# Loading x by halves, and another split of the modulation blocks over the first feed-forward's rounds

## The diff under test

The front loads x in two halves of 512 columns: the first half, then blocks 1 to 3, the first weight chunk, the second half of x, and blocks 4 to 7. The second half of x is transposed between the products of group 0's first chunk, and the first group's products have a function of their own. The later blocks are split 21, 24 and 19 over the rounds; since 21 is no multiple of eight, a quad can be summed in two parts that two fold matmuls add. While the rounds run, the sync engine asks for a new chunk when the chunk that held its buffer is due, not one chunk ahead. Small setups of VectorE and ScalarE (page rows, the forget gate's rounding, the halving of the gates) move behind round 0's input half. In the second sub-layer ScalarE copies the later norms' vectors before the last group's second rounding, not after that group's gate.

```diff
 def ada_after():
-    plan, i = {(0, 0, 1): (4, 5), (0, 0, 2): (6, 7)}, FIRST
+    plan = {(0, 0, 1): (4, 5), (0, 0, 2): (6, 7)}
+    i = FIRST
     for g in range(FG):
-        steps = {0: (4, 5, 6), 10: (0, 1, 2, 4)}.get(g, (0, 1, 2, 3, 4, 5, 6) if g < ROUNDS[0][1] else (0, 1, 2, 4, 5, 6))
-        for step in steps:
+        for step in {0: (4, 5, 6), 8: (0, 1, 2, 3, 4, 5, 6), 9: (0, 1, 2, 3, 4, 5, 6), 10: (0, 1, 2, 4, 5)}.get(g, (0, 1, 2, 4, 5, 6)):
             plan[(g, step // 4, step % 4)] = (i,)
             i += 1
...
             def w_refill(c):
-                while next_w[0] < FREE_FROM + 6 and (WIDE_FROM if next_w[0] == NEW_SLOT else before_in_slot(next_w[0])) <= c + 1:
+                ahead = 0 if c < WIDE_FROM - 1 else 1
+                while next_w[0] < FREE_FROM + 6 and (WIDE_FROM if next_w[0] == NEW_SLOT else before_in_slot(next_w[0])) <= c + ahead:
                     load_chunk()
...
-            for j in range(TT):
-                sp.dma_start(x[:, j, :], a["x_in"][j * 128:(j + 1) * 128, :]).then_inc(ev(f"x_in{j}"), 16)
+            def load_x(half):
+                w = slice(512 * half, 512 * half + 512)
+                for j in range(TT):
+                    sp.dma_start(x[:, j, w], a["x_in"][j * 128:(j + 1) * 128, w]).then_inc(ev("x_rest" if half else f"x_in{j}"), 16)
+            load_x(0)
+            for i in range(1, 4):
+                ada_load()
             load_chunk()
-            for i in range(1, FIRST):
+            load_x(1)
+            for i in range(4, FIRST):
                 ada_load()
             load_chunk()
             for i in range(ADA_RING):
                 ada_load()
+            load_chunk()
             ada_bias_load(1)
-            load_chunk()
...
             def fold(quad):
-                pe.wait_ge(ev("sums_copied"), quad + 2)
-                pe.matmul(ps[:, fold_bank(quad), :], cst("fold"), ada_sums[:, :], start=True, stop=True).then_inc(ev("folded"), 1)
+                n = parts_of(quad)
+                pe.wait_ge(ev("sums_copied"), STAGES + n[-1] + 1)
+                mm = pe.matmul(ps[:, fold_bank(quad), :], cst("fold"), ada_sums[:, :], start=True, stop=len(n) == 1)
+                if len(n) > 1:
+                    mm = pe.matmul(ps[:, fold_bank(quad), :], cst("fold"), ada_part[:, :], start=False, stop=True)
+                mm.then_inc(ev("folded"), 1)
...
+            def first_products(q):
+                c = AT["in", 0, 0, q]
+                pe.wait_ge(ev("hi_done"), c + 1)
+                w = lambda u, width: (w_hi[cut_set(c)][:, u:u + width], w_lo[cut_set(c)][:, u:u + width])
+                tiles = range(4 * q, 4 * q + 4)
+                for k, col in enumerate((0, 256, 128, 384)):
+                    into = ps[:, 4 + k, :]
+                    if k == 0:
+                        for t in tiles:
+                            pe.wait_ge(ev("h_hi"), t + 1)
+                            pe.matmul(into, w(t % 4 * 512, 128)[0], big_hi[0][:, t, :], start=t == 0, stop=False)
+                        pe.wait_ge(ev("lo_dve"), c + 1)
+                        for t in tiles:
+                            pe.matmul(into, w(t % 4 * 512, 128)[1], big_hi[0][:, t, :], start=False, stop=False)
+                        for t in tiles:
+                            pe.wait_ge(ev("h_lo"), t + 1)
+                            mm = pe.matmul(into, w(t % 4 * 512, 128)[0], big_lo[0][:, t, :], start=False, stop=t == KT - 1)
+                    else:
+                        for t in tiles:
+                            mm = parts(into, w(t % 4 * 512 + col, 128), (big_hi[0][:, t, :], big_lo[0][:, t, :]), t == 0, t == KT - 1)
+                            if (q, k, t) == (0, 3, 1):
+                                first_turn(1)
...
+                    if q == 0 and k < 2:
+                        pe.wait_ge(*((ev("x_right"), 2) if k else (ev("x_rest"), 16 * TT)))
+                        turn_x(2 * k, 1, 2)
+                        turn_x(2 * k + 1, 1, 0)
+                    for i in ADA_AFTER.get((0, q, k), ()):
+                        ada(i)
+            first_products(0)
+            first_products(1)
...
             scale_first(0)
+            cut_until(0)
+            low_first(0)
+            x_right()
+            scale_first(1)
             cut_until(1)
...
-            scale_first(1)
+            low_first(1)
...
+                    if name == "gr" and q == 0:
+                        act.wait_ge(ev("vectors_turned"), 2)
+                        act.wait_ge(ev("qr_roped"), 1)
+                        act.activation(vectors[:, :], ps[:, 3, 0:256], ACT.Identity).then_inc(ev("vectors_made"), 1)
...
                 elif name == "gr":
                     act.wait_ge(ev("w_used"), c + 1)
                     act.activation(gate_r[:, :], ps[0:ROWS, 2, :], ACT.Silu).then_inc(ev("gr_made"), 1)
-                    act.wait_ge(ev("vectors_turned"), 2)
-                    act.wait_ge(ev("qr_roped"), 1)
-                    act.activation(vectors[:, :], ps[:, 3, 0:256], ACT.Identity).then_inc(ev("vectors_made"), 1)
```

More of the change, by code:

```diff
@@ L62 @@
 QUADS = ADA_ITEMS // KT
-CUT_ADA = ()
+STAGES = FIRST // 4
 RAW_RING = 4
@@ L165, in ada_used_after, with round_of, sums_plan, sums_after @@
 def ada_used_after(g, step):
[L167 to L174, removed]
+    return max([FIRST] + [i + 1 for (h, q, k), items in ADA_AFTER.items() for i in items if i >= FIRST and (h, 4 * q + k) <= (g, step)])
+def round_of(g):
+    return [r for r, (g0, g1) in enumerate(ROUNDS) if g0 <= g < g1][0]
+def sums_plan():
+    ends = {}
+    for (g, q, k), items in ADA_AFTER.items():
+        for i in items:
+            if i >= FIRST:
+                ends[(i // KT, round_of(g))] = (g, 4 * q + k, i)
+    return [(quad, r, g, step, i) for (quad, r), (g, step, i) in ends.items()]
+SUMS = sums_plan()
+ROUND_OF_ADA = {i: round_of(g) for (g, q, k), items in ADA_AFTER.items() for i in items}
+def sums_after(g, step):
+    return [n for n, (_, _, h, at, _) in enumerate(SUMS) if (h, at) == (g, step)]
+def closes(n):
+    return SUMS[n][4] % KT == KT - 1
+def parts_of(quad):
+    return [n for n, v in enumerate(SUMS) if v[0] == quad]
 def out_tiles(n):
@@ L216 @@
 NCONST = const_layout()
-NFIRST = CONST["sel_first"][1]
+NFIRST = CONST["fold"][1]
 def core_tables(core):
@@ L404, in build_step @@
         cond_act = put("cond_act", [128, KT, 32], R_HTS)
[L405 to L409, removed]
+        ada_sums, mod_rows, ada_bias, ada_part = (put(t, [128, 512], R_T + KB8 + u * 2048) for u, t in enumerate((
+            "ada_sums", "mod_rows", "ada_bias", "ada_part")))
         first_ada = [*ada_w, *(put(f"ada_w{3 + s}", [128, 4, 512], R_G + s * KB8) for s in range(4)), put("ada_w7", [128, 4, 512], R_GATE)]
@@ L659, in _ @@
                         for k in range(4):
-                            if fold_after(g, q, k) is not None:
-                                store_quad(fold_after(g, q, k))
+                            for n in sums_after(g, 4 * q + k - 1):
+                                if closes(n):
+                                    store_quad(SUMS[n][0])
                             for i in ADA_AFTER.get((g, q, k), ()):
@@ L803, in ada @@
                 into = ps[:, ada_bank(i), :]
[L804 to L812, removed]
-                else:
[L814 to L817, removed]
+                if i < FIRST:
+                    first, last = i % 4 == 0, i % 4 == 3
+                else:
+                    first, last = i % KT == 0 or ROUND_OF_ADA[i - 1] < ROUND_OF_ADA[i], i in [v[4] for v in SUMS]
+                    if first:
+                        pe.wait_ge(ev("sums_copied"), STAGES + parts_of(i // KT - 2)[-1] + 1 if i // KT > 2 else STAGES)
@@ L818, in ada, with first_turn @@
+                pe.wait_ge(*ada_landed(i))
+                for u in range(4):
+                    mm = pe.matmul(into[32 * u:32 * u + 32, :], cond_act[:, 2 * (i % 4) + u // 2 if i < FIRST else i % KT, :],
+                                   (first_ada[i] if i < FIRST else ada_w[i % ADA_RING])[:, u, :], start=first, stop=last)
                 mm.then_inc(ev("ada_used"), 1)
-            def first_turn(half):
-                pe.wait_ge(ev("sums_copied"), half + 1)
+            def first_turn(stage):
+                pe.wait_ge(ev("sums_copied"), stage + 1)
@@ L833, in turn_tile, with turn_x @@
+                mm.then_inc(ev("folded"), 1)
+            def turn_x(j, half, bank):
+                for t in range(4):
+                    mm = pe.transpose(ps[:, bank, t * 128:(t + 1) * 128], x[:, j, (4 * half + t) * 128:(4 * half + t + 1) * 128], ident)
+                mm.then_inc(ev("turned"), 1)
             def turn_tile(n, j, bank):
                 for half in range(2):
-                    if n:
-                        pe.wait_ge(ev("normed"), j + 1)
+                    pe.wait_ge(ev("normed"), j + 1)
@@ L853, in _ @@
             first_turn(0)
+            def first_products(q):
```

(147 more changed lines are left out.)

70 lines of the change are left out of this document (12 added, 58 removed).

## The computation

```python
mods = (jax.nn.silu(c) @ w_ada[l] + b_ada[l]).reshape(B, 1, N_MOD, D_MODEL)   # per layer
sh, sc, g = mods[:, :, 0], mods[:, :, 1], mods[:, :, 2]
f = _swiglu(x * (1.0 + sc) + sh, w_ffn_in[l, 0], w_ffn_out[l, 0])
x = _layernorm(DEEPNORM_ALPHA * x + 0.5 * g * f, ln_g[l, 0], ln_b[l, 0])
# then a mixer (attention and retention heads, or a short convolution) with mods 3 to 5,
# and a second swiglu with mods 6 to 8, each closed by the same kind of norm
```

## Where the time went without the edit

| what | before |
|---|---|
| time, median of 3 runs | 1122.94 us (1122.51 to 1123.31) |
| profiled execution: its time, its span | 1125.21 us, 1122.8 us |
| spans of the 8 cores | 1114.6 to 1122.8 us |
| TensorE busy | 1039.6 us (93%) |
| VectorE busy | 618.7 us (55%) |
| ScalarE busy | 447.3 us (40%) |
| DMA, mean rate | 244 GB/s |
| chain that ended last: TensorE, VectorE, DMA, ScalarE | 77%, 9%, 5%, 4% |

### Profiler output for the unedited kernel

The page is one execution under the profiler, slowest core; times in us unless marked ns, Lnnn a source line. Parts: engine busy times, 40 slices in busy tenths (PEclk is TensorE's granted clock), DMA queues, the critical chain, the costliest instruction groups (busy, mean ns, idle before and its releaser), DMA issues.

```text
span 1122.8 us, 11729 instructions; the slowest of 8 cores (1114.6 to 1122.8 us)
## 1 busy us (share of the span) xinstructions
PE 1039.6 (93%) x4797; PEld 679.5 (61%) x4797; DVE 618.7 (55%) x649; ACT 447.3 (40%) x456; POOL 22.1 (2%) x36
## 2 busy tenths in 40 slices
PE   3889899999999999997999799989999999978995
PEld 2546457866667766686887347756655665545663
DVE  1332122332222522355443567389999999989986
ACT  2222112112222221237224531157776776646773
POOL 0000000000000000000000200000000000000000
PEclk9799899999999999998999865699999999989998
DMA  9989976367785278463223724589999999999970
GB/s 268 336 276 331 293 252 232 113 228 287 289 290 210 75 299 294 169 177 122 104 84 103 264 112 150 184 279 323 327 345 328 344 337 335 325 342 308 339 280 11
DMA packets 42088, 274.14 MB, mean 244 GB/s; under 512 B 6300, under 2 KB 7004, under 8 KB 10804
## 3 DMA queue, kind: packets, MB, share of 16 engines
q1 hardware_dynamic: 39796, 260.76, 68.1%
q0 software_dynamic: 2240, 12.63, 3.5%
HBM read 271.93 MB, written 1.44 MB: 243 GB/s over the span
## 4 chain that ended last, share of the span: by engine, by line
PE 77%; DVE 9%; DMA 5%; ACT 4%; issue 2%; SPq 1%; DVEq 0%; ACTq 0%
PE ps L792 63%; PE ps L816 6%; DMA ada_w<-w_ada 5%; DVE w_lo L1585 3%; ACT w_hi L1251 2%; PE ps L1080 1%; PE ps L1155 1%; PE ps L1104 1%; PE ps L1108 1%; PE ps L831 1%; DVE x L2000 1%; DVE stats L2001 1%; PE ps L1121 1%; PE ps L1036 1%; PE ps L1130 0%
## 5 line engine op out<-in xcount | busy, mean ns | idle before, releaser
L1585 DVE TENSOR_TENSOR w_lo<-raw,w_hi 128x2048 fp32r<-128x2048 f32 x162 | 370.3, 2291 | 264.3 <-ACT w_hi L1251 263.6
L1251 ACT ACTIVATE w_hi<-raw 128x2048 fp32r<-128x2048 f32 x166 | 317.4, 1913 | 303.0 <-PE ps L792 271.2
L792 PE MATMUL ps<-w_hi,h_hi 128*68 128x512 f32 (+1 forms) x416 | 164.9, 396 | 7.5 <-DVE w_lo L1585 6.6
L792 PE MATMUL ps<-w_hi,h_lo 128*68 128x512 f32 (+1 forms) x416 | 163.8, 394 | 0.0
L792 PE MATMUL ps<-w_lo,h_hi 128*68 128x512 f32 (+1 forms) x416 | 163.4, 393 | 0.0
L792 PE MATMUL ps<-h_hi,w_hi 128*128 128x512 f32 x376 | 156.3, 416 | 0.0
L792 PE MATMUL ps<-h_hi,w_lo 128*128 128x512 f32 x376 | 147.7, 393 | 0.0
L792 PE MATMUL ps<-h_lo,w_hi 128*128 128x512 f32 x376 | 147.6, 393 | 0.0
L792 PEld LDWEIGHTS ps<-h_hi,w_hi 128*128 128x128 f32 x376 | 71.3, 190 | 70.8 <-issue 58.1
L816 PE MATMUL ps<-ada_w,cond_act 128*32 128x512 f32 x576 | 82.4, 649 | 28.1 <-DMA ada_w<-w_ada 28.1
L792 PEld LDWEIGHTS ps<-w_hi,h_hi 128*68 128x68 f32 (+1 forms) x416 | 62.6, 151 | 38.8 <-DVE w_lo L1585 7.3
(11 more groups left out here) (303 smaller groups left out, 989.3 us busy)
## 6 DMA issues: line engine op xcount, KB each, us to landing
raw<-w_all SPq DMA_DIRECT2D x166, 1024.0 KB, 13.6
ada_w<-w_ada SPq DMA_DIRECT2D x72, 1024.0 KB, 9.2
x<-x_in SPq DMA_DIRECT2D x4, 512.0 KB, 10.6
ada_bias<-b_ada SPq DMA_DIRECT2D x8, 256.0 KB, 4.8
m_lng<-ln_g POOLq DMA_DIRECT2D x5, 272.0 KB, 6.5
m_lnb<-ln_b POOLq DMA_DIRECT2D x5, 272.0 KB, 10.3
m_gate<-mods POOLq DMA_DIRECT2D x5, 264.0 KB, 5.5
decay<-t_decay SPq DMA_DIRECT2D x1, 1088.0 KB, 8.8
```

Of the source, the lines that this page charges most:

```text
L792: mm = pe.matmul(into, l, r, start=first and step == 0, stop=final and step == 2)
L1251: act.activation(w_hi[cut][:, :], raw[slot][:, :], ACT.Identity).then_inc(ev("hi_done"), 1)
L1585: dve.tensor_tensor(w_lo[cut][:, :], raw[slot][:, :], w_hi[cut][:, :].bitcast(F32), ALU.subtract).then_inc(ev("lo_dve"), 1)
```

## On the chip

The edit cost 1.4% of the run time.

The changed kernel took 1138.88 us (median of 4, 1134.87 to 1154.74) against 1122.72 us before: a ratio of 1.0145, 95% interval 1.012 to 1.0169. It is slower by 1.45%. The profiled execution took 1139.44 us, with a span of 1137.3 us.

The account below looks back on a forecast made before the run. Through round 0's input half the order and rate of loads were taken as the bound, then TensorE working without a wait until round 2's input half ends. 3 + 12 + 3 - 3 - 1 = 14 us gave 1109 us, range 1102 to 1118.

Parts of the forecast that it names:

- from the output half on nothing absorbs the gain: After round 0's input half: the gain won in front, summed to 14 us, was to reach the end undiminished.
- The strongest other way that the prediction named: Round 0 stays DMA-bound at 282 GB/s, gains 3 us; round 2 waits 9 us plus 3: 1132 us; slower overall 0.06.
- Half of x and a chunk less ahead of the first vectors, 3 us of 6 kept at modulation block 8: Front: 2 MB less to load before the first vectors saves 6 us at 336 GB/s; 3 kept before block 8.
- 12 of 16 us of stalls and cold clock come back in round 0: Round 0's input half: about 16 us are stalls and cold clock; 12 us of them were expected back.
- the 18 us of the sum (3 + 12 + 3): Lead by round 0's output half: front 3 us, stalls and cold clock 12, three blocks moved out 3.
- the two stated causes: Round 0's 12 us: waiting for a cut one chunk older, and six blocks per group instead of seven.
- Three blocks leave round 0 and return in round 2, at 3 us each way, and 1 us for stalls and split sums: Rounds 0 and 2: 3 us gained, 3 us returned, 1 us lost; two round 2 groups carry seven blocks.
- The moved copy of the vectors at zero: Second sub-layer: ScalarE's earlier copy of the vectors was expected to change the time by zero.

## Looking back

### Why the prediction was wrong

The prediction was 1109 us, from 1102 to 1118, with a chance of 0.90 for faster; the kernel took 1138.88 us and was slower by 1.45%.

**The main cause of the outcome.** The change takes away TensorE's waits for modulation blocks, which had differed from core to core (from 30 to 230 us they came to 6.7 to 12.3 us before, and to none after), and so brings the two cores of a pair (0/1, 2/3, 4/5, 6/7) into step: they reach the same products within a us or two of each other. A pair that restarts dense products in step is often held at a granted TensorE clock of 0.81, mostly for 100 to 160 us at a time. The distance between the spans of a pair fell from 4.8 us (median before) to 1.5 us, and the share of pairs held rose from 12 of 128 to 24 of 80. As the slowest core sets the time, one held pair of the four is enough. A held core did 535 matmuls in 135 us where an undisturbed one did 598, and its span was 26 us longer, though the clocks of the two had risen to 1.00 only about 0.5 us apart at 707 us. With the odd cores alone made 7.9 us late by extra matmuls the changed kernel took 1119.65 us and 2 of 40 pairs were held; with the same work given to both cores of two pairs it took 1161.43 us and 11 of 16 were. The step that failed was "from the output half on nothing absorbs the gain", said of what follows round 0: it took TensorE's speed behind the front as given, while that speed depends on what the neighbouring core does at the same moment. The strongest other way that the prediction named, a front still bound by the DMA with added loads in round 2 (1132 us), did not happen either; its time is near the measured one by accident.

**Without held pairs the gain was smaller than forecast, and in part another one.** Where no pair was held, the changed kernel took 1113.3 to 1114.9 us, and the kernel before 1121.0 to 1125.5 us: about 9 us of the 14 forecast. ScalarE's moved copy of the vectors, booked at zero, was worth 5.6 us alone, so an estimate of 3 us is left for the whole front, if the two add up. That these times lie within the range of 1102 to 1118 us is therefore partly luck. On the slowest core of before, core 2, the span fell by 11.8 us. The terms, on that core:

- *Half of x and a chunk less ahead of the first vectors, 3 us of 6 kept at modulation block 8, the first block of the rounds.* Wrong in sign. The first product starts almost 6 us earlier (30.83 against 36.51 us), but block 8 came at 61.63 us, not 59.33. The second half of the front runs through more work of VectorE, scaling and the chunk's rounding, ahead of the second products.
- *12 of 16 us of stalls and cold clock come back in round 0.* Right in kind and too small: the output half started 18.6 us earlier (162.8 against 181.45 us) although the front had lost 2.3. Of these 20.9 us 3 are the three blocks moved out, so all of the 16 us came back or a little more. No wait for a block is left of 12.3 us. That the lead at this point met the 18 us of the sum (3 + 12 + 3) is luck: two errors cancel. Of the two stated causes one was not needed: with 24 blocks in round 0 again and all else changed there was no wait for a block either.
- *Three blocks leave round 0 and return in round 2, at 3 us each way, and 1 us for stalls and split sums.* The give-back was mis-sized: of the lead of 18.6 us 14.2 us were left at round 1's output half and 6.8 us after round 2, where the sum had 14. The setups that moved behind round 0 delay its drain (a wait of 1.9 us, and a product at a granted clock of 0.50 to 0.67 that takes 4.54 instead of 2.95 us). In round 2 it is the three blocks (3 us), more folds, and a longer wait for the last sums (1.9 against 1.4 us) with a fall of the clock to 0.73 behind it.
- *The moved copy of the vectors at zero.* Wrong. TensorE had waited 4.3 us for that copy in the second sub-layer; alone in the kernel before it gave 5.6 us (1122.65 to 1117.04 us). The prediction gave no reason for the zero and named no wait of that stage.

**What stays open.** A pair in step is not always held: of 41 pairs whose spans were within 1 us of each other 15 were not, and what decides among them is not known. Nor is it known why more pairs than before, 11 of 16, were held with both cores of two pairs late. Which part of the change removes the waits and brings the cores together, the halves of x, the order of the refills or the moved setups, was not tried apart; the split of the blocks does not, nor does the moved copy, as the pairs stayed 1.5 us apart with the old split and 5.1 us with the copy alone. That the waits for blocks had parted the cores is read from one profile of each kernel: the start of round 0's output half was spread over 8.0 us on the eight cores before and over 2.6 us after.

### What to carry to other kernels

Before a gain is booked on a kernel that runs on all cores, look at the spans and clocks of every core, not at the slowest alone: stalls that differ from core to core also keep the cores out of step, and to take them away can cost more than they did. When the time moves the wrong way, compare matmuls done per stretch on a fast and a slow core with the granted clock beside them, before searching for a new wait. And look up each small piece of a change in the waits of its own stage; here the one put at zero was worth 5.6 us.

### What the runs showed of the hardware

- A third level of TensorE's granted clock, 0.81, beside 0.50 and 1.00. It begins in the same 2 us on both cores of a pair, 6 to 11 us after both have restarted dense products, and in the changed kernel was mostly held for 100 to 160 us. The Trainium skill, TensorE: Matmul & The Clock Gate, section "Seeing it yourself", tells of a peak-current limiter that takes a whole die to 13/16 of the clock once three of its cores run dense matmuls. The level agrees with these traces (13/16 is 0.8125). The extent and the condition do not: here pairs are held, with the other pair of the die at 1.00, and from 220 to 460 us all eight cores ran with TensorE busy for 239.3 to 240 of 240 us at a granted clock of 1.00.
- The distance between the cores of a pair goes with the hold: by the ends of their spans, 26 of 41 pairs under 1 us were held, 12 of 41 from 1 to 2 us, 11 of 86 from 2 to 4 us, 5 of 152 over 4 us. By the clock's rise before a hold, 6 of 10 pairs at most 1 us apart were held, and none of 22 further apart.
